# Encoder block on eight cores: the last merge columns in token halves around the output projection, the last down-projection by chunks, and new instruction orders

## What was changed

In tiles 5 to 7 the merge columns 4 to 7 are all split into token halves. Chunks 0 and 1 of the output projection come between the halves: six half columns, chunks 0 and 1, the two remaining half columns, chunk 2, two transposes, chunk 3. The first three up columns' first halves and the other two transposes follow, taken from the up-projection's function. VectorE and ScalarE get matching orders, and some scratch buffers move. The last tile's second down-projection half runs chunk by chunk in banks 4 to 7 with all three weight blocks in place, and each chunk has its own root, scaling and store. In other stages calls change places on TensorE, ScalarE and VectorE; of these the diff below shows a part.

```diff
@@ TensorE
-        def half_projections(ti, m, a, w, pr):
+        def half_projections(ti, m, a, w, pr, k_w):
...
-        def w_out(ti):
...
+        def w_out(ti, j, w0, w1):
+            if ti == F0:
+                pe.wait_ge(*on("mg_add", ti, 7))
+                pe.wait_ge(*on("merged2"))
+            else:
+                for m in range(4, 8):
+                    pe.wait_ge(*on("mg_add", ti, m, j // 2))
...
@@ ffn_up
-                    if c == 0:
-                        norm_T(2, ti, 0, 0)
-                        norm_T(2, ti, 1, 2)
-                        pe.wait_ge(*on("nm_c", 2, ti, 0))
-                        pe.wait_ge(*on("nm_c", 2, ti, 1))
-                        up_column(ti, 0, gw, vw, 0)
-                        up_column(ti, 1, gw, vw, 0)
-                        norm_T(2, ti, 2, 4)
-                        norm_T(2, ti, 3, 6)
-                        pe.wait_ge(*on("nm_c", 2, ti, 2))
-                        up_column(ti, 2, gw, vw, 0)
-                        pe.wait_ge(*on("nm_c", 2, ti, 3))
+                    for j in (2, 3):
+                        pe.wait_ge(*on("nm_c", 2, ti, j))
@@ ffn_down, last tile
-                for h in range(2):
+                for kb in range(3):
+                    down_block(ti, 0, kb)
+                ws = [weights(ti, "dn", 1, kb)[1] for kb in range(3)]
+                for j in DOWN_J:
+                    take(4 + j, ("dn", ti, 1, j), ("dn_w", ti, 1, j))
                     for kb in range(3):
-                        down_block(ti, h, kb)
+                        for k8 in range(8):
+                            mm = pe.do.matmul(dn_bank(ti, 1, j), fT[:, kb * 8 + k8, j * 128:(j + 1) * 128], ws[kb][:, k8, :],
+                                              start=(kb == 0 and k8 == 0), stop=(kb == 2 and k8 == 7))
+                    mm.then_inc(*up("p_ffn", "dn", ti, 1, 2, j))
@@ ffn_down, other tiles
             down_block(ti, 0, 1)
-            sums(nx, 6)
             kx, wx = weights(nx, "xb", 0)
             xb_pair(nx, 2, wx)
+            sums(nx, 6)
@@ own_tile
+                k3, w3 = weights(ti, "mp", 3)
+                half_projections(ti, 6, 0, w3, 1, k3)
+                k2, w2 = weights(ti, "mp", 2)
+                half_projections(ti, 4, 0, w2, 3, k2)
+                half_projections(ti, 5, 0, w2, 2, k2)
+                half_projections(ti, 7, 0, w3, 0, k3)
+                half_projections(ti, 5, 1, w2, 2, k2)
+                half_projections(ti, 4, 1, w2, 3, k2)
+                o0, wo0 = weights(ti, "wo", 0)
+                o1, wo1 = weights(ti, "wo", 1)
+                w_out(ti, 0, wo0, wo1)
+                w_out(ti, 1, wo0, wo1)
+                half_projections(ti, 7, 1, w3, 2, k3)
+                half_projections(ti, 6, 1, w3, 3, k3)
+                w_out(ti, 2, wo0, wo1)
+                norm_T(2, ti, 0, 0)
+                norm_T(2, ti, 1, 2)
+                w_out(ti, 3, wo0, wo1)
...
+                up_column(ti, 0, gw, vw, 0)
+                norm_T(2, ti, 2, 4)
+                up_column(ti, 1, gw, vw, 0)
+                norm_T(2, ti, 3, 6)
+                up_column(ti, 2, gw, vw, 0)
@@ VectorE, wo_norm
+            half_merge(ti, 4, 0)
+            half_merge(ti, 5, 0)
+            half_merge(ti, 6, 0)
+            half_merge(ti, 7, 0)
+            half_merge(ti, 5, 1)
             wo_y(ti, 0)
+            half_merge(ti, 4, 1)
+            wo_x(ti, 0)
+            half_merge(ti, 7, 1)
+            half_merge(ti, 6, 1)
             wo_y(ti, 1)
-            wo_x(ti, 0)
             wo_x(ti, 1)
+            norm_h(2, ti, 0)
+            norm_h(2, ti, 1)
             wo_y(ti, 2)
-            norm_h(2, ti, 0)
+            wo_x(ti, 2)
+            norm_out(ti, 1)
             wo_y(ti, 3)
-            wo_x(ti, 2)
-            norm_h(2, ti, 1)
-            norm_out(ti, 1)
             wo_x(ti, 3)
             norm_h(2, ti, 2)
             norm_h(2, ti, 3)
@@ VectorE, ffn_down, last tile
+                for j in DOWN_J:
+                    down_w(ti, 1, j)
+                    TT(stat[:, S_D + j:S_D + j + 1], stat[:, Q_D + j:Q_D + j + 1], stat[:, Q_D + NJ + j:Q_D + NJ + j + 1],
+                       ALU.add).then_inc(*up("v_ffn", "dn_s", ti, j))
+                    down_out(ti, j)
+                return
@@ VectorE, ffn_down, tiles 5 and 6
+                dt_c(nx)
                 dt_a(nx)
-                dt_c(nx)
                 xb_conv(nx, 0)
+                xb_conv(nx, 1)
                 dt_L(nx)
-                xb_conv(nx, 1)
                 xb_conv(nx, 2)
+                split(nx)
+                down_w(ti, 0, 2)
+                down_w(ti, 0, 3)
                 decays(nx)
                 down_w(ti, 0, 0)
-                split(nx)
-                down_w(ti, 0, 3)
                 down_w(ti, 0, 1)
-                down_w(ti, 0, 2)
@@ ScalarE, ffn_down, last tile
                 down_square(ti, 0, *DOWN_J)
-                down_square(ti, 1, *DOWN_J)
+                for j in DOWN_J:
+                    down_square(ti, 1, j)
+                    act.wait_ge(*on("dn_s", ti, j))
+                    rstd(S_D + j, R_DN + j, 1, C_EPS, "a_ffn", "dn_r", ti, j)
+                return
@@ ScalarE, ffn_down, tiles 5 and 6
                 dt_out(nx)
+                dt_log(nx)
                 xb_in(nx, 0)
+                xb_out(nx, 0)
                 decays_out(nx)
-                dt_log(nx)
                 xb_in(nx, 1)
-                xb_out(nx, 0)
-                xb_out(nx, 1)
                 xb_in(nx, 2)
-                down_square(ti, 0, 3)
-                down_square(ti, 0, 0)
+                down_square(ti, 0, 1)
                 down_square(ti, 0, 2)
-                down_square(ti, 0, 1)
+                down_square(ti, 0, 3)
+                down_square(ti, 0, 0)
```

More of the change, by code:

```diff
@@ L306, in f_acc, with two_of @@
         return gen[:, 4 + 2 * (c % 4) + k, :]
-    def two_of(j):
-        return gen[0:2, 8:10, :] if j == HALO else gen[:, 2 * j:2 * j + 2, :]
+    def two_of(ti, j):
+        if j == HALO:
+            return gen[0:2, 8:10, :]
+        return two_at(2 * j if ti == F0 else (2, 10, 4, 6)[j])
     def rows_of(j):
@@ L331, in halves, with dn_bank @@
         return ap.rearrange("p (a t) -> p a t", a=2) if ti == F0 else ap
+    def dn_bank(ti, h, j):
+        return bank[j + 4 * h] if ti == NT - 1 else bank[j]
     def dw1(j):
@@ L376, in pe_program @@
         frees = {}
+        up_w = []
         def take(b, at, *freed):
@@ L614, in half_projections @@
             mm.then_inc(*up("p_mix", "mp", ti, m, a))
-        def w_out(ti):
[L617 to L635, removed]
+            if a == 1:
+                tally.same(("w_free", k_w), ("mp", ti, m, 1))
+        def w_out(ti, j, w0, w1):
[5 more added lines that the diff above has]
+                    pe.wait_ge(*on("mg_add", ti, m, j // 2))
+            for h, w in ((0, w0), (1, w1)):
+                b = 2 * wo_pr(ti, j) + h
+                take(b, ("wo", ti, j, h), ("wo_y", ti, j))
+                for kc in range(8):
+                    if j == HALO:
+                        mm = pe.do.matmul(bank[b][0:2, :], merged2[:, kc, :], w[:, kc, :], start=(kc == 0), stop=(kc == 7))
+                    else:
+                        mm = pe.do.matmul(bank[b], mergedT[:, kc, j * 128:(j + 1) * 128], w[:, kc, :], start=(kc == 0), stop=(kc == 7))
+            mm.then_inc(*up("p_mix", "wo", ti, j))
         def xb_kept(ti, i):
@@ L732, in up_column @@
                     if a == 0:
+                        for j in (0, 1):
+                            pe.wait_ge(*on("nm_c", 2, ti, j))
                         take(b, ("f", ti, c, k), ("f_free", ti, c))
@@ L752, in ffn_up @@
             for c in range(24):
-                if c % 4 == 0:
+                if c == 0 and ti > F0:
+                    gk, gw, vk, vw = up_w
+                elif c % 4 == 0:
                     gk, gw = weights(ti, "ug", c // 4)
@@ L890, in own_tile @@
             z_chunk(ti, 3, 1, zk1, zw1, 3)
-            ri(ti, 0)
+            to_tokens(ti, 1, ssd_at())
             if ti == F0:
                 y_T(ti - 1, 3)
+            ri(ti, 1)
+            ri(ti, 0)
             to_tokens(ti, 2, ssd_at())
@@ L936, in own_tile @@
             merges(ti)
-            w_out(ti)
+            if ti == F0:
+                k0, w0 = weights(ti, "wo", 0)
+                k1, w1 = weights(ti, "wo", 1)
+                for j in wo_chunks(ti):
+                    w_out(ti, j, w0, w1)
+                tally.same(("w_free", k0), ("wo", ti, j))
+                tally.same(("w_free", k1), ("wo", ti, j))
+            else:
+                k3, w3 = weights(ti, "mp", 3)
[16 more added lines that the diff above has]
+                w_out(ti, 3, wo0, wo1)
+                tally.same(("w_free", o0), ("wo", ti, 3))
+                tally.same(("w_free", o1), ("wo", ti, 3))
+                gk, gw = weights(ti, "ug", 0)
+                vk, vw = weights(ti, "uv", 0)
```

(108 more changed lines are left out.)

79 lines of the change are left out of this document (28 added, 51 removed).

## What the kernel has to compute

```python
h = rmsnorm(x, mix_pre_norm)
u_z, u_xbc, u_dt, u_ly, u_lx, u_g = split(h @ w_in)
y_a = ssd_mixer(u_z, u_xbc, u_dt, ...)
y_b = rglru_mixer(u_ly, u_lx, ...)
g = sigmoid(u_g + gate_b)
merged = g[0] * (y_a @ w_proj_ssm) + g[1] * (y_b @ w_proj_lru)
x = x + rmsnorm(merged @ w_out, mix_post_norm)
h = rmsnorm(x, ffn_pre_norm)
f_gate, f_val = split(causal_dwconv(h @ w_ffn_up))      # 2 x 3072 columns
f = (gelu(f_gate) * f_val) @ w_ffn_down
x = x + rmsnorm(f, ffn_post_norm)
```

## Baseline

| | |
|---|---|
| time, median of 3 runs | 1796.13 us (1794.5 to 1797.25) |
| profiled execution, its own time | 1781.95 us |
| its span | 1780.4 us (eight cores: 1775.8 to 1780.4) |
| granted TensorE clock, mean of each core | 0.925 to 0.929 |
| TensorE matmuls busy | 1460.2 us (82%) |
| VectorE busy | 1217.3 us (68%) |
| ScalarE busy | 1121.2 us (63%) |
| GpSimd busy | 197.6 us (11%) |
| TensorE's share of the chain that ended last | 55% |

### One profiled run, no edit

How to read it: one execution, slowest core, us unless ns; L and a number is a source line. 1 busy time by engine, 2 the same in 40 slices (tenths; PEclk the granted TensorE clock), 3 DMA queues, 4 the chain that set the end, 5 groups by cost and what they waited for, 6 DMA issues and landing times.

```text
span 1780.4 us, 26313 instructions; the slowest of 8 cores (1775.8 to 1780.4 us)
## 1 busy us (share of the span) xinstructions
PE 1460.2 (82%) x8649; PEld 770.2 (43%) x8786; DVE 1217.3 (68%) x1762; ACT 1121.2 (63%) x1983; POOL 197.6 (11%) x257
## 2 busy tenths in 40 slices
PE   3566666756888969999788998988989899798997
PEld 2233333333444447654444544444544444345443
DVE  2578787878498457646986684669568565975862
ACT  3478797976798146536982673589367437953641
POOL 5002020200000003200000231000013200000330
PEclk9777777769899979999999999999999999999998
DMA  9999999996022523424227233432633243243342
GB/s 234 190 152 105 140 108 140 108 110 132 34 96 96 190 93 121 166 99 162 96 95 242 114 142 119 170 138 72 213 119 142 98 182 123 96 139 145 142 151 86
DMA packets 79946, 235.87 MB, mean 132 GB/s; under 512 B 5442, under 2 KB 51778, under 8 KB 60356
## 3 DMA queue, kind: packets, MB, share of 16 engines
q1 hardware_dynamic: 31828, 195.09, 30.8%
q0 software_dynamic: 47984, 39.10, 21.2%
HBM read 259.63 MB, written 47.19 MB: 172 GB/s over the span
## 4 chain that ended last, share of the span: by engine, by line
PE 55%; DVE 18%; issue 13%; ACT 10%; DMA 3%; DVEq 0%; POOL 0%; another core or an unknown queue 0%; ACTq 0%; POOLq 0%; SPq 0%
PE ps_pair L399 33%; PE ps_pair L798 8%; DVE s_gen L1559 4%; ACT s_gen L988 4%; PE ps_pair L490 3%; PE ps_pair L746 3%; DMA s_slot<-w_in 2%; DVE s_h_tok L1559 2%; DVE s_ybuf L1556 2%; DVE s_MT L1556 2%; DVE s_gen L1701 1%; PE ps_pair L632 1%; DVE s_ssm_state L1556 1%; ACT s_ya_tok L988 1%; DVE s_gen L1556 1%
## 5 line engine op out<-in xcount | busy, mean ns | idle before, releaser
L1559 DVE SCALAR_TENSOR_TENSOR s_gen<-ps_pair,s_cvec,s_gen 128x510 f32<-128x510 f32 (+3 forms) x690 | 465.7, 742 | 98.8 <-ACT s_edge L988 92.8
L399 PE MATMUL ps_pair<-s_regB,s_slot 128*128 128x512 bf16 (+1 forms) x1920 | 416.9, 373 | 27.6 <-DVE s_gen L1559 13.8
L399 PE MATMUL ps_pair<-s_hT,s_slot 128*128 128x512 bf16 (+2 forms) x1508 | 340.4, 379 | 40.3 <-DVE s_gen L1559 11.0
L988 ACT ACTIVATE s_gen<-ps_pair,s_cvec 128x512 f32<-128x512 f32 x294 | 212.1, 772 | 189.5 <-PE ps_pair L399 141.2
L399 PEld LDWEIGHTS ps_pair<-s_regB,s_slot 128*128 128x128 bf16 x1968 | 193.1, 100 | 235.6 <-issue 42.4
L399 PEld LDWEIGHTS ps_pair<-s_hT,s_slot 128*128 128x128 bf16 x1552 | 152.2, 101 | 211.8 <-issue 68.2
L2189 POOL TENSOR_TENSOR s_regA<-s_gen 128x512 bf16<-128x512 f32 x96 | 125.5, 1308 | 748.7 <-ACT s_gen L988 748.7
L798 PE MATMUL ps_pair<-s_slot,s_regA 128*128 128x512 bf16 x755 | 169.4, 382 | 3.6 <-POOL s_regA L2189 2.9
L988 ACT ACT_TABLE_LOAD x110 | 141.1, 1283 | 40.3 <-PE ps_pair L536 12.2
L988 ACT ACTIVATE s_ya_tok<-ps_pair 128x512 bf16<-128x512 f32 (+2 forms) x49 | 36.4, 743 | 182.2 <-PE ps_pair L632 89.6
L988 ACT ACTIVATE s_gen<-s_gen 128x512 f32<-128x512 f32 (+1 forms) x144 | 112.5, 781 | 16.8 <-DVE s_gen L1559 12.4
(11 more groups left out here) (217 smaller groups left out, 2105.0 us busy)
## 6 DMA issues: line engine op xcount, KB each, us to landing
s_slot<-wscr SPq DMA_DIRECT2D x145, 1024.0 KB, 5.7
s_x_tok<-x SPq DMA_DIRECT2D x36, 512.0 KB, 10.8
wscr<-w_up POOLq DMA_DIRECT2D x12, 1024.0 KB, 81.8
out<-s_x_tok SPq DMA_DIRECT2D x16, 512.0 KB, 3.3
wscr<-w_down POOLq DMA_DIRECT2D x6, 1024.0 KB, 81.2
s_slot<-w_in POOLq DMA_DIRECT2D x4, 1024.0 KB, 49.5
wscr<-w_in POOLq DMA_DIRECT2D x4, 1024.0 KB, 89.4
wscr<-s_slot SPq DMA_DIRECT2D x4, 1024.0 KB, 12.3
```

The source lines that it names most:

```text
L399: mm = pe.do.matmul(out, w[:, kc, co:co + 128], act_T[:, kc, cs], start=(kc == 0), stop=(kc == 7))
L988: return act.do.activation(out=out, in_=in_, func=func, **kw)
L1559: return dve.do.scalar_tensor_tensor(out=out, in0=a, scalar=s, in1=b, op0=op0, op1=op1)
```

## Expected

TensorE was taken to bound the four own tiles, so only its idle time could be won. Seam 6 plus end 5.3 minus 1 for weights made 10 us off 1796.1: 1786 us, range 1777 to 1797.

## Timing with the edit

New time over old: 0.9873, so faster.

Measured beside each other, the changed kernel took 1773.7 us and the kernel before 1795.6 us, a ratio of 0.9873 [0.9854, 0.9892]. The same two kernels measured again later gave 1777.6 against 1786.6 us, a ratio of 0.9951 [0.9937, 0.9966]. The two ratios don't agree; most of the difference lies in the kernel before (9 us), less in the changed one (4 us). The profiled execution of before (1781.95 us) is nearer to the second. Both ratios lie clear of 1; how much of the first 22 us belongs to the change is what the experiments are for. In some executions of either kernel the cores of one die show a lower granted clock and the time is longer (1869 us in one of the four first ones of the changed kernel); all ratios here are of executions without that.

The account below looks back on a forecast made before the run.

Parts of the forecast that it names:

- The new orders in the scan and down-projection stages I count as zero, give or take 5 us: Scan and down-projection stages: reordered calls gain nothing, give or take 5 us, as they shift waits under 1 us each.
- a danger only: Strongest way to slower: busier TensorE is granted a lower clock than 0.925, time then 1802 us; slower had chance 0.10.
- The premise: Four own tiles: TensorE bounds them, nine tenths or more busy in most slices; only its idle time can be won.
- the gain is 2 us in each of the three later tiles, 6 us in all: Seam between mixer and feed-forward: the new order leaves less TensorE waiting, 2 us less per later tile, 6 us in all.
- about 8.5 us: Last tile's seam: TensorE's idle time before the change, of which roughly 6 us were to stay.
- the end of the last tile: Tail from the last square: chunk by chunk, about 3.8 instead of 9.1 us stay behind TensorE, 5.3 us less.
- a microsecond for three weight blocks: Last tile's down-projection: its three weight blocks must all lie ready first, which may cost a microsecond.

## Review

### Why the prediction was wrong

The forecast was 10 us off 1796, to 1786 us within 1777 to 1797. The recorded time, 1773.7 us, lies below that range. Measured again, the change took 9 us off (ratio 0.9951), the size that was forecast, but by luck: one part was forecast to gain 6 us and cost 9, another was counted as nothing and gained 10, and the two errors nearly cancel.

**Main cause of the gain.** The kernel is faster by its new orders and its shorter end, against a seam (the stretch between mixer and feed-forward) that costs time. Measured alone, the new orders take 10 us off (ratio 0.9942), the chunkwise last down-projection 5 us (0.9971), and the new order of merges, output projection and first up columns in tiles 5 to 7 adds 9 us (1.0052). The product of the three is 0.9965. The whole change measured 0.9951, and beside it the change without that new order around the output projection 0.9900.

**The failed step: "The new orders in the scan and down-projection stages I count as zero, give or take 5 us".** It rested on the waits being under 1 us each. The moved calls in the scan, gate and recurrence stages of the four own tiles alone, on TensorE, VectorE and ScalarE, took 10 us off (0.9946 [0.9930, 0.9962]). In tile 4 it was 4 us (183.0 to 179.1): the same matmuls were busy 3.2 us less, as the granted clock rose from 0.96 to 0.98 of the higher level, and idle time fell by 0.8 us. In tile 7's scan stage six waits of up to 0.9 us for mixing weights, 4.5 us in all, became three of 3.3 us for scaled states, and the stage 1.7 us shorter; 0.9 us of it was lost again between the output projection and the down-projection behind it. Tile 5 became 2.2 us shorter. So small waits do add up, but the largest single piece, 3.2 us, came with the clock, which the prediction listed as a danger only. Which of the moved calls does it, and why the clock was higher, was not shown. The premise was also read too high: TensorE was 90% or more busy in 15 of the 30 slices of the profile from tile 4 on, not in most (10 of the 20 in the second half), which leaves more idle time outside the seam than the prediction allowed for.

**The failed step: "the gain is 2 us in each of the three later tiles, 6 us in all", from less waiting at the seam.** The waits of the new order came out nearly as drawn (1.75 us, forecast as 1.2; 0.18 and 1.51 as 1.5; 3.35 as 3). The balance was wrong. It set roughly 6 us of waits after the change against "about 8.5 us" before, but the waits that it read before, 1.94, 2.91 and 1.8 us, make 6.7. With all waits counted on both sides, as far as the fourth up column, TensorE waits 8.2 us at tile 7's seam after the change and 8.0 us before. Even this tile, where no weights came late, is only 0.5 us shorter with the new order than without it (245.0 against 245.5 us from down-projection to down-projection).

In tiles 5 and 6 the prediction followed only engines and not the weights. The output projection now starts two half columns, 3.5 us, earlier, while its second weight block is loaded behind two 512 KB loads of the next tile. TensorE waited 2.6 to 8.9 us a core for it, where before there was at most 0.7 us, and on some cores the projection behind the wait ran at the lower clock for part of its time (on one, 9.89 instead of 7.07 us). Issuing the two loads behind the weights, and nothing else, took the changed kernel from 0.9951 to 0.9889 of before and the slowest core's tiles 5 and 6 back by 6.5 and 4.2 us, while tile 7 stayed as it was: nearly all of the seam's cost is the late weights. With them earlier the seam measures like no seam (0.9889 [0.9868, 0.9910] against 0.9900 [0.9885, 0.9914]); a gain of its own isn't shown.

The order of the loads is told by the changed kernel's trace. The second weight block's load, issued at 1265.7 us behind the two loads, was waited for until 1279.8, 14 us, where the median load of 1 MB in that trace lands after 6.5 us. Issued ahead of them it was there within 10.2 us. The two loads, 1 MB together, take 3.2 us at the 323 GB/s that this stretch moved (an estimate from that row), and the wait was 3.70 us. The Trainium skill, "DMA: Bandwidth & Descriptors", section "Queues, rings and completion order", says that each DMA engine consumes the descriptors of a ring in order; with all these loads on the one hardware queue of SyncE, the trace agrees.

**The right step: the end of the last tile.** Forecast were 5.3 us less behind the last square, and a microsecond for three weight blocks. The stretch behind the last matmul went from 12.5 to 7.1 us, and no wait for weights came: the term is 5.4 us, and 5 us measured alone. Only the microsecond for the weights was not needed.

**The range.** Of the recorded 22 us, the parts explain 6 to 9. Another 9 us lie in the times of the kernel before, 1795.6 us in the first measurement and 1786.4 and 1786.6 us in the two later ones, and 4 us in the changed kernel's. The two later measurements ran on two different chips and agree; on which chip the first ran isn't on record. None of the executions of before at 1795 us was traced, so their cause stays open, and with it why the recorded time fell below the range.

### What to carry to other kernels

When an order brings a consumer forward, follow its weights on the load queue too, and let no prefetch for later work leave ahead of them. Waits of under a microsecond that come back in every round and tile add up (4.5 us in one stage here) and deserve a term of their own, and a wait on TensorE may be followed by a stretch at half the clock: price it from what the matmuls behind it take. Measure the parts of a bundled change alone; here one part hid 9 us of loss, and moving one load gave 11 us back.

### What was not expected of the hardware

- With a wait of 3.70 us ahead of the output projection the mean granted clock was 0.77 over the 15 us around it, against 1.00 where no wait was, and the 32 matmuls behind it took 2.8 us longer. The two levels are 2.4 GHz for 1.00 and 1.2 GHz for half of it. The Trainium skill, "TensorE: Matmul & The Clock Gate", section "Wait — 56ns, not 53.3ns?", gives 215.7 ns from one 512-column matmul to the next at full clock and 426.7 ns at half; the traces here have 7.07 / 32 = 221 ns without the wait, which agrees with the first, and 9.89 / 32 = 309 ns behind it, a mix of the two.
- In tile 4 the same wait of 2.33 us was followed by 5.21 us for 16 matmuls before and by 3.61 us with the new orders of the stages ahead of it. Ahead of the output projection of tile 6, waits of 2.74 and 2.56 us on two cores of one execution were followed by 7.07 and 8.57 us for 32 matmuls. The length of the wait alone didn't settle the clock; what does was not tested.
- The wait for late weights differed by core, 2.6 to 8.9 us in one execution of the changed kernel, and the time is that of the slowest: the cores of before lay within 1775.8 to 1780.4 us, those of the changed kernel within 1756.0 to 1771.8.
